# A projection's fp32 products replaced by three products of split operands each, in a three-block fp32 kernel

## The edit

The eight 128-column pieces of `proj2` join the list of pieces to split, each used by an attention block and a gating block, and each block takes 4 x 3 split products in place of 4 plain ones. VectorE splits the two inputs, and the high and low parts of the pieces are made at the evictions. The parts of the inputs lie where the attention's scores, probabilities and output lay.

```diff
-        proj2.append(dict(u=u, c0=c0, w=w, items=[
-            plan.block(u, n == ns[-1] and s == 1, n=n, col=n * P - c0, src=s) for s in (0, 1) for n in ns]))
+        of = {n: plan.split(u, n * P - c0, w) for n in ns}
+        items = [plan.block(u, n == ns[-1] and s == 1, n=n, col=n * P - c0, src=s, half=of[n]) for s in (0, 1) for n in ns]
+        for it in items[len(ns):]:
+            plan.splits[it["half"]]["done"] = it["done"]
+        proj2.append(dict(u=u, c0=c0, w=w, items=items))
...
# TensorE
             for g in proj2:
-                unit_ready(g["u"])
-                w = slot(g["u"], 2, 4, g["w"])
+                lo = slot(g["u"], KD, g["w"], of=LOW_SLOT)
                 for it in g["items"]:
+                    pe.wait_ge(S("w_split"), it["half"] + 1)
                     pe.wait_ge(S("evacuated"), it["b"] - 3)
 
                     pe.wait_ge(S("sgu_read" if it["src"] == 0 else "sgo"), 1)
+                    hi_x, lo_x = ((A_HI, A_LO), (S_HI, S_LO))[it["src"]]
                     for k in range(4):
-                        m = pe.matmul(ps[:, it["b"] % 4, 0:T], w[:, it["src"], k, it["col"]:it["col"] + P],
-                                      (AO, SGO)[it["src"]][:, k, :], start=(k == 0), stop=(k == 3))
+                        kw = 4 * it["src"] + k
+                        wl = lo[:, kw, it["col"]:it["col"] + P]
+                        for j, (w, a) in enumerate(parts(w_hi[:, it["half"] % HI, kw, :], wl, hi_x[:, k, :], lo_x[:, k, :])):
+                            m = pe.matmul(ps[:, it["b"] % 4, 0:T], w, a, start=(k == 0 and j == 0), stop=(k == 3 and j == 2))
...
# ScalarE
-            for i, g in enumerate(proj2):
+            for g in proj2:
                 for it in g["items"]:
                     evacuate(it, (SQ, XN)[it["src"]][:, it["n"], :])
-                high_parts(starts["out2"] + min(2 * i + 1, 3))
+                    if it["src"] == 1:
+                        high_parts(min(it["half"] + HI, starts["out2"] + 3))
...
# VectorE
-            softmax(in2, lambda h: C("causal"), lambda c: dve.tensor_copy(AO[:, c, :], ps[:, 7, 0:T]),
-                    gating_values, "g_final")
+            def attended(c):
+
+                link(dve.tensor_copy(A_HI[:, c, :], ps[:, 7, 0:T]))
+                return tt(A_LO[:, c, :], ps[:, 7, 0:T], A_HI[:, c, :].bitcast(F32), ALU.subtract)
+
+            softmax(in2, lambda h: C("causal"), attended, gating_values, "g_final")
...
-            link(tt(SGO, SGO, UA, ALU.mult), "sgo")
-            for i, g in enumerate(proj2):
-                if i > 0:
-                    low_parts(starts["out2"] + 2 * i - 1, "ff1")
+            link(tt(SGO, SGO, UA, ALU.mult))
+            link(dve.tensor_copy(S_HI, SGO))
+            link(tt(S_LO, SGO, S_HI.bitcast(F32), ALU.subtract), "sgo")
+            for g in proj2:
                 for it in g["items"]:
                     waits("evacuated", it["b"] + 1)
                     n = it["n"]
...
                         link(tt(GB[:, n, :], GB[:, n, :], XN[:, n, :], ALU.mult))
                         link(tt(MG[:, n, :], GA[:, n, :], GB[:, n, :], ALU.add))
+                        low_parts(min(it["half"] + HI, starts["out2"] + 3), "ff1")
                         split(MG, n)
```

More of the change, by code:

```diff
@@ L371, in build @@
         u_lo = arena_parts("u_lo", 6 * 1024, KD * UCOL)
+        merge_parts = arena_parts("merge_parts", 15 * 1024, 4 * 1024)
         arena = sb("arena", [P, 26 * 1024 + 64])
@@ L485, in build @@
         PT = ar(16 * K1, 2, 512)
-        AO = ar(17 * K1, 4, T)
-        SGO = ar(18 * K1, 4, T)
+        SGO = ar(15 * K1, 4, T)
+        S_LO, S_HI, A_HI, A_LO = [merge_parts[:, K1 * i:K1 * i + K1].rearrange("p (k t) -> p k t", k=4) for i in range(4)]
         VSN = ar(19 * K1, NT, 512)
```

## The program it belongs to

```python
y_attn = moba_attention(q.reshape(hs), k.reshape(hs), v.reshape(hs)) @ w_proj_attn[l]
y_sgu = spatial_gating(jax.nn.gelu(u), jax.nn.gelu(vs), g_sgu[l], w_sgu[l], b_sgu[l]) @ w_proj_sgu[l]
merged = jax.nn.sigmoid(ga) * y_attn + jax.nn.sigmoid(gb) * y_sgu
x = x + gate1 * (merged @ w_out[l])
```

## Baseline

| | |
|---|---|
| median of 3 runs (lowest to highest) | 2227.48 us (2227.2 to 2231.66) |
| the profiled execution: time, span of its trace | 2228.9 us, 2227.0 us |
| busy: PE / PE weight loads / DVE / ACT | 1709.3 / 1185.0 / 806.3 / 518.4 us |
| span 1689.0 to 1717.5 us (`proj2`): busy PE / DVE / ACT, granted clock | 28.50 / 19.03 / 8.79 us of 28.50, 1.00 |
| high part of one weight piece (ACT, L1353, 214 of them) | 1051 ns mean |
| ACT in the last part of `in2`: eviction of a scaled block (L1375), copy of turned probabilities (L1598) | 0.51 us, 0.58 us |

### One profiled run, no edit

The page is one execution under the profiler, slowest core; times in us unless marked ns, Lnnn a source line. Parts: engine busy times, 40 slices in busy tenths (PEclk is TensorE's granted clock), DMA queues, the critical chain, the costliest instruction groups (busy, mean ns, idle before and its releaser), DMA issues.

```text
span 2227.0 us, 33960 instructions
## 1 busy us (share of the span) xinstructions
PE 1709.3 (77%) x14948; PEld 1185.0 (53%) x14948; DVE 806.3 (36%) x1263; ACT 518.4 (23%) x841; POOL 77.7 (3%) x126
## 2 busy tenths in 40 slices
PE   7999986666666665665665666665999999999997
PEld 5997842222322321332232222232998999998997
DVE  5766620100100100010010010011875889688777
ACT  3420210000000000000000000000673664366664
POOL 0134000000000000000000000000000000000000
PEclk9999987777777777777877787778999999999999
DMA  9967989999999999999999999999545659754541
GB/s 370 340 257 279 377 370 430 430 431 433 432 429 435 432 430 432 431 434 433 430 433 431 432 433 431 434 429 406 204 165 182 199 181 364 242 169 128 167 133 67
DMA packets 139013, 760.70 MB, mean 342 GB/s; under 512 B 7943, under 2 KB 96775, under 8 KB 106920
## 3 DMA queue, kind: packets, MB, share of 16 engines
q1 hardware_dynamic: 130648, 737.35, 81.8%
q0 software_dynamic: 4608, 16.78, 2.1%
q10 hardware_dynamic: 3664, 5.24, 0.6%
HBM read 756.20 MB, written 3.14 MB: 341 GB/s over the span
## 4 chain that ended last, share of the span: by engine, by line
DMA 51%; PE 42%; DVE 4%; ACT 1%; issue 1%; SPq 0%; DVEq 0%; ACTq 0%
DMA arena<-in_w_exp_up 25%; DMA arena<-in_w_exp_gate 24%; PE ps L839 19%; PE ps L1164 6%; PE ps L1301 4%; PE ps L790 2%; PE ps L712 1%; DMA arena<-in_w_in 1%; PE ps L1282 1%; PE ps L998 1%; PE ps L833 1%; DMA ring<-in_w_ada 1%; PE ps L1210 1%; ACT w_hi L1353 1%; DVE ring_lo L1733 1%
## 5 line engine op out<-in xcount | busy, mean ns | idle before, releaser
L1164 PE MATMUL ps<-arena,const 128*32 128x352 f32 x2816 | 326.1, 621 | 253.7 <-DMA arena<-in_w_exp_up 133.4
L1164 PEld LDWEIGHTS ps<-arena,const 128*32 128x32 f32 x2816 | 103.8, 138 | 465.9 <-DMA arena<-in_w_exp_up 167.5
L839 PE MATMUL ps<-u_hi,w_hi 128*128 128x258 f32 x960 | 277.3, 289 | 1.3 <-DVE ring_lo L1733 1.1
L839 PE MATMUL ps<-u_lo,w_hi 128*128 128x258 f32 x960 | 272.9, 284 | 0.0
L2141 DVE TENSOR_TENSOR tail<-tail,ps 128x704 f32<-128x704 f32 x15 | 13.3, 887 | 714.6 <-PE ps L1164 714.6
L1733 DVE TENSOR_TENSOR ring_lo<-ring,w_hi 128x1024 fp32r<-128x1024 f32 x214 | 260.2, 1219 | 32.4 <-ACT w_hi L1353 30.9
L839 PE MATMUL ps<-u_hi,ring_lo 128*128 128x258 f32 x960 | 269.1, 280 | 0.0
L1353 ACT ACTIVATE w_hi<-ring 128x1024 fp32r<-128x1024 f32 x214 | 224.1, 1051 | 54.0 <-PE ps L1301 34.6
L1164 PE MATMUL ps<-ring,const 128*32 128x352 f32 x1024 | 124.6, 650 | 80.2 <-DMA ring<-in_w_exp_gate 42.5
L839 PEld LDWEIGHTS ps<-u_hi,w_hi 128*128 128x128 f32 x960 | 181.6, 189 | 7.3 <-issue 5.2
L839 PEld LDWEIGHTS ps<-u_hi,ring_lo 128*128 128x128 f32 x960 | 183.3, 191 | 0.0
(11 more groups left out here) (321 smaller groups left out, 2467.8 us busy)
## 6 DMA issues: line engine op xcount, KB each, us to landing
arena<-in_w_exp_gate SPq DMA_DIRECT2D x45, 2816.0 KB, 35.5
ring<-in_w_exp_down SPq DMA_DIRECT2D x31, 3072.0 KB, 33.0
arena<-in_w_exp_up SPq DMA_DIRECT2D x32, 2816.0 KB, 36.0
ring<-in_w_in SPq DMA_DIRECT2D x36, 1536.0 KB, 7.0
arena<-in_w_exp_down SPq DMA_DIRECT2D x16, 3072.0 KB, 36.5
ring<-in_w_exp_gate SPq DMA_DIRECT2D x15, 2816.0 KB, 30.6
ring<-in_w_exp_up SPq DMA_DIRECT2D x15, 2816.0 KB, 30.2
ring<-in_w_ada SPq DMA_DIRECT2D x24, 1536.0 KB, 7.2
```

The costliest lines, as they stand in the source:

```text
L839: m = pe.matmul(ps[:, bank, 0:a.shape[-1]], w, a, start=(k == 0 and j == 0), stop=(k == KD - 1 and j == 2))
L1164: m = pe.matmul(ps[32 * j:32 * j + 32, bank + h, 0:FJ // 2], XCUR[:, k, :], SPACE[at][:, a:a + FJ // 2], start=(k == 0), stop=(k == KD - 1 ...
```

## A guess before measuring

TensorE was taken to set the pace where the change acts, waiting on VectorE's added work. The projection stage's 4.6 us and ScalarE's 2.2 us delay ahead of it summed to 6.8 us more: 2234.3 us, range 2227.5 to 2239.5.

## On the chip

New time over old: 1.0053, so slower.

| | before | after |
|---|---|---|
| median of 6 runs (lowest to highest) | 2228.11 us (2225.69 to 2231.66) | 2240.13 us (2236.13 to 2244.13) |
| span of the profiled execution | 2227.0 us | 2240.0 us |

The ratio is 1.0053, with a 95% interval from 1.0044 to 1.0063: slower by 12 us (by the interval, 9.8 to 14.0).

A forecast was written before the change was run, and what follows sets the result against it.

The forecast's parts named there:

- both mechanisms: In `proj2`, TensorE waits for VectorE, 4.6 us more; ahead of it, ScalarE's added work delays attention's last product, 2.2 us.
- the price of TensorE's work behind the waits: In the second block's projections, split products were priced at 0.119 us each, with no term for a lower clock.
- Split products are cheaper on TensorE: In the second block's projections, 192 split products need 22.8 us against 27.86 for 64 plain ones: 5.1 us less.
- VectorE sets the pace inside the projection: In `proj2`, a gating block takes VectorE about 2.95 us against TensorE's 1.43; the stage takes 32.4 us, 4.6 more.
- ScalarE waits for the first group's weights: Ahead of `proj2`, weights land at 1680.5 us; high part, eviction and copy delay attention's last product by 2.2 us.
- The way to the other side: Whole kernel: VectorE and ScalarE keep up, early load free, TensorE's 5.1 us saved, 2222.4 us; faster by over 0.2%: 0.07.

## Looking back

### Why the prediction named the right cause and came out too low

The prediction was 2234.3 us, a loss of 6.8 us, in a range of 2227.5 to 2239.5; measured were 2240.1 us, a loss of 12.0 (ratio 1.0053, interval 1.0044 to 1.0063). The direction and both mechanisms hold. The main cause of the loss is that the change puts work of VectorE and ScalarE in front of TensorE at two places. TensorE then waits, and after these waits it runs part of its next work at half clock. With the same operations only started in another order and the first weights loaded earlier, the kernel took 2225.3 us, so the loss lies in these waits and what follows them. The step that failed is the price of TensorE's work behind the waits: the sum put the clock at nothing, with every product at the full-clock pace of 0.119 us. In the trace three stretches behind the waits ran at granted clocks of 0.70 to 0.82 and took 5.7 us more.

- *Split products are cheaper on TensorE.* It was said that 192 of them need 22.8 us where 64 plain ones took 27.86. With most of VectorE's low parts left out, TensorE was busy 23.0 us in the stretch. This gain is real, and the waits buried it.
- *VectorE sets the pace inside the projection.* It was said that a gating block takes VectorE 2.95 us against 1.43 on TensorE, and that the stretch to the output projection grows by 4.6 us to 32.4. Measured were 2.84 us a block and 32.83 us, 4.97 more: three waits of about 1.15 us inside and one of 5.2 us at the end. With the low parts shrunk to almost nothing the three waits were gone, the last was 2.4 us, the stretch took 25.4 us, and the kernel came to 2230.6 us (ratio to the kernel before 1.0007, interval 0.9998 to 1.0017). That VectorE's low parts set this pace, and not ScalarE's high parts, is shown by that run, where ScalarE still made them all.
- *ScalarE waits for the first group's weights.* It was said that this delays the attention's last product by 2.2 us: the load lands 6.3 us after its issue, then a high part, an eviction, a copy. The load was as forecast (6.29 us), but the delay was 3.5 us. The term left out a table load of ScalarE of 1.28 us. In the kernel before, the copy behind this load was done 1.35 us before TensorE needed it; now the high part stands ahead of the table load, so it came after the wait. With the weights loaded some 20 us earlier the delay was gone, and the kernel took 2234.3 us (ratio 1.0030, interval 1.0021 to 1.0040).
- *What was not in the sum: TensorE's clock.* Behind the 3.5 us wait, the same products took 5.67 us in place of 4.11, at a granted clock of 0.70. Behind the 5.2 us wait, the output projection's first group took 11.13 us in place of 8.54, at 0.76; and the first group of the next layer 9.71 in place of 8.16, at 0.82. Together that is 5.7 us. With the 5.2 us filled by matmuls on constants both later groups ran at 1.00 again, 8.78 and 8.19 us, though the output projection began no earlier; with the early load the first of the three pieces was back at 4.11 us and 1.00. So the idle time is shown to be the reason, though not how long a wait it takes. The section "HAM oscillation" of the Trainium skill's page "TensorE: Matmul & The Clock Gate" says that waits between bursts of matmuls put the clock back to the lower rate, so that the next burst starts slow; behind the waits of 3.5 and 5.2 us these traces agree (0.70 and 0.76).
- *The way to the other side.* It was said that TensorE's 5.1 us would come off whole if the other engines kept up and the early load cost nothing. With the early load, and VectorE making the low parts before the gate products, the kernel took 2225.3 us, ratio 0.9991 (0.9980 to 1.0003): the loss was gone, but a wait of 3.0 us before the output projection stayed and no gain could be measured.

Added up from the two traces, from the last common point in the projection ahead to the next layer: 3.5 (wait for the load) + 5.0 (projection) + 5.7 (clock) - 0.2 (rest) = 14.0 us. The two spans differ by 13.0, since the traced execution after was 0.9 us ahead where that stretch begins; the medians differ by 12.0. With the two missed terms, the table load (1.3 us) and the clock (5.7 us), the sum would have been 6.8 + 7.0 = 13.8 us, against the 14.0 of these two traces; the 12.0 of the medians has an interval from 9.8 to 14.0.

### What to carry to other kernels

When TensorE's work is traded for preparation on other engines, compare what those engines need per block, in the order of their streams, with TensorE's new and shorter time per block, and look for the point where a piece is first asked for, above all its load. Price each wait that this makes twice: its own length, and the half clock of the products behind it. Here that second price lay between next to nothing (8.78 us in place of 8.54, behind 3.0 us) and 2.7 us (6.84 in place of 4.11, behind 3.5 us) for the work right behind the wait. Before giving the preparation up, move in the stream what TensorE waits for ahead of what nobody waits for yet; here that, with an earlier load, took back 14 us without removing an operation, though no gain over the kernel before was left.

### What the runs showed of the hardware

- The clock's loss reaches further than the wait. Ahead of the first group of the next layer, TensorE ran 12 small products in 1.41 us and then idled 0.77 us, the same in the kernel before and in all the changed ones. The group ran at 0.82 where the output projection's first group had run at 0.75 or 0.76, and at 1.00 in the other three changed kernels and the kernel before. The length of the wait alone does not decide either: 2.4 us were followed by 0.85, 3.0 us in another kernel by 1.00; and a wait of 3.5 us at one place was followed by 0.70 in two kernels and 0.56 in a third. What decides was not tried.
- A table load cost 1.28 us and no more than hundredths besides: the high part ahead of it ended at 1680.70 us, the load ran from 1680.71, and the eviction began at 1682.01. The Trainium skill's page "ScalarE: Activation LUTs", in "What ACT_TABLE_LOAD costs", gives the load about 1283 ns and a drain of about 1380 ns besides. The load's length agrees with this trace; no such drain is seen in it.
